# A transformer block on eight cores: the two programs joined into one, the low-rank gate products spread over a tile, and the fill matmuls at three turns taken out

### What is the reference?

```python
f = _swiglu(_rmsnorm(h, ffn1_pre_g), ffn1_w_gate, ffn1_w_up, ffn1_w_down)      # F = 2816
h = h + 0.5 * _rmsnorm(f, ffn1_post_g)
u = _rmsnorm(h, mix_pre_g)
proj = u @ w_in            # nq, nkc, nvc, nks, nvs, nkw, nvw, ngate, gq, gk, gv, gdown, gog
o_nsa = _rmsnorm(_nsa(...), nsa_out_g)     # compressed, selected and windowed attention, 4 heads
g_pre = gdown @ gla_gate_up + gla_gate_bias                  # rank 16, to 256 columns
g_log = log_sigmoid(g_pre) / 16
o_gla = _rmsnorm(_gla(gq, gk, gv, g_log), gla_out_g) * silu(gog)
h = h + _rmsnorm(concat([o_nsa, o_gla]) @ w_out, mix_post_g)
f = _swiglu(_rmsnorm(h, ffn2_pre_g), ffn2_w_gate, ffn2_w_up, ffn2_w_down)
h = h + 0.5 * _rmsnorm(f, ffn2_post_g)
h = h + _rmsnorm((p @ ple_proj) * sigmoid(h @ ple_gate), ple_post_g)
```

### Which lines change?

The second program's streams become functions (`sp_late`, `pool_late`, `act_late`, `dve_late`, `pe_late`) that are called at the end of the first program's streams; their text is otherwise moved as it was, with waits on semaphores where the end of the first program had ordered the engines. The four gate products of rank 16 (`gate_inputs`), which stood behind the tile gv 1, are issued among its chunks and those of gv 2. The 14, 4 and 8 calls of identity matmuls at the turns are taken out; those of the warm-up at the start stay. The sums and rows of norms 3 and 4 come two chunks earlier on TensorE, norm 3 is summed in two parts, ScalarE rounds kc and vc inside the loop ahead of norm 3, VectorE empties the tiles 0 to 3 one chunk earlier, and gv0 and gv1 are rounded at the tiles tok 1 and tok 2.

```diff
@@ -171,7 +171,9 @@
 
 ROUND_AT = {}
 for _u in range(U_IN, UNIT_OF["gv3"]):
-    ROUND_AT.setdefault(last_tile(_u), []).append(_u + SLOTS)
+
+    _v = {UNIT_OF["gv0"]: V_AT["tok", 1], UNIT_OF["gv1"]: V_AT["tok", 2]}.get(_u + SLOTS, last_tile(_u))
+    ROUND_AT.setdefault(_v, []).append(_u + SLOTS)
 
 
 def tile_owner(v):
@@ -605,7 +607,7 @@
     NTH = {k: n for n, k in enumerate(NORM_ORDER)}
 
 
-    PARTS = {k: [range(0, 3), range(3, 6), range(6, 8)] if k == 2 else [range(KC)] for k in NORM_ORDER}
+    PARTS = {k: [range(0, 3), range(3, 6), range(6, 8)] if k == 2 else [range(0, 4), range(4, 8)] if k == 3 else [range(KC)] for k in NORM_ORDER}
     ADDED = [(k, c) for c in range(1, KC) for k in (1, 0)] + \
             [(k, c) for k in NORM_ORDER[2:] for part in PARTS[k] for c in part[1:]]
 
@@ -1158,6 +1160,662 @@
...
+    def sp_late(sp):
+        sp.wait_ge(v_ready, len(V_TILES))
...
+    def pool_late(pool):
+        pool.wait_ge(v_ready, len(V_TILES))
+        pool.memset(qz[:, :, :, :], 0.0).then_inc(q_zeroed, 1)
...
+    def act_late(act):
...
+    def dve_late(dve):
...
+                dve.wait_ge(masks_made, 13)
...
+    def pe_late(pe_):
...
+        pe_.wait_ge(g_dve, G_SCANNED + 2)
+        pe_.wait_ge(gx_ready, 4)
+        pe_.wait_ge(cmp_kept, 4)
+        for j in range(4):
+            for i in range(4):
+                t, pair = 2 * j + i // 2, i % 2
+                mm = pe_.transpose(PS[:, 4 + j, i * P:(i + 1) * P], gx[:, pair, t * P:(t + 1) * P], ident[:, :])
+            mm.then_inc(kend_turned, 1)
+        pe_.wait_ge(mask_rounded, 1)
+        pe_.wait_ge(masks_made, 13)
+        for v in range(len(V_TILES) - 3, len(V_TILES) - 1):
+            pe_.wait_ge(*bank_emptied(v))
+        scores(0)
+        pe_.wait_ge(*bank_emptied(len(V_TILES) - 1))
+        scores(1)
...
@@ -1224,6 +1882,7 @@
             sp.wait_ge(w1_used, 2 * NW1)
             for u in range(RAW_MORE + RAWS, RAW_MORE + RAWS + 4):
                 sp_load(sp, u)
+            sp_late(sp)
 
         @block.gpsimd
         def _(pool):
@@ -1252,6 +1911,7 @@
                                pattern=[[1, P]], channel_multiplier=-1).then_inc(masks_made, 1)
             pool.wait_ge(masks_made, 12)
             pool.memset(gla_causal[0:CHUNK, CHUNK:P], 0.0).then_inc(masks_made, 1)
+            pool_late(pool)
 
         @block.scalar
         def _(act):
@@ -1323,8 +1983,8 @@
                 act_input(act, 0, c)
                 act_square(act, 3, c, fT, f_done)
                 act_square(act, 4, c, xT, x_done)
-            for n in ("kc", "vc"):
-                act_round(act, UNIT_OF[n], (f_ready, R_OUT))
+                if c in (4, 5):
+                    act_round(act, UNIT_OF[("kc", "vc")[c - 4]], (f_ready, R_OUT))
             act_sqrt(act, 3)
             act_input(act, 1, 0)
             act_sqrt(act, 4)
@@ -1367,6 +2027,7 @@
 
                     act.wait_ge(g_dve, G_SCANNED + 1)
                     act.activation(gx_, gx_, ACT.Exp, scale=1.0 / GATE_NORM).then_inc(g_act, 1)
+            act_late(act)
 
         @block.vector
         def _(dve):
@@ -1462,23 +2123,26 @@
                     dve_keep(dve, LAST, 11 + c)
             dve_input(dve, 0, KC - 1)
             dve_rest(dve, UNIT_OF["kc"])
-            for c in range(1, KC):
-                dve_add(dve, 3, c)
+            for part in PARTS[3]:
+                for c in part[1:]:
+                    dve_add(dve, 3, c)
             dve_rest(dve, UNIT_OF["vc"])
             dve_norm(dve, 3)
-            for c in range(1, KC):
-                dve_add(dve, 4, c)
+            for part in PARTS[4]:
+                for c in part[1:]:
+                    dve_add(dve, 4, c)
             for c in range(KC):
                 dve_residual(dve, 3, c)
                 if c == 1:
                     dve_norm(dve, 4)
                 if c > 0:
                     dve_input(dve, 1, c - 1)
-                for v in {4: (0, 1), 5: (2,), 6: (3,)}.get(c, ()):
+                for v in {3: (0, 1), 4: (2,), 5: (3,)}.get(c, ()):
                     empty_tile(dve, "dve", v)
             dve_input(dve, 1, KC - 1)
-            for c in range(1, KC):
-                dve_add(dve, 5, c)
+            for part in PARTS[5]:
+                for c in part[1:]:
+                    dve_add(dve, 5, c)
             for v in (4, 5):
                 bias_tile(dve, v)
             dve_norm(dve, 5)
@@ -1540,6 +2204,7 @@
                 if V_TILES[v] == ("gv", 4):
                     dve.wait_ge(g_act, 4)
                     dve.tensor_tensor(gx_, gx_, gk[:, :, :].rearrange("p a b -> p (a b)"), ALU.mult).then_inc(g_dve, 1)
+            dve_late(dve)
 
         @block.tensor
         def _(pe_):
@@ -1591,8 +2256,8 @@
                 return mm
 
 
-            NORMS_AT = {(4, 3): lambda: pe_sum_up(pe_, 3), (4, 6): lambda: pe_row(pe_, 3),
-                        (5, 2): lambda: pe_sum_up(pe_, 4), (5, 5): lambda: pe_row(pe_, 4),
+            NORMS_AT = {(4, 1): lambda: pe_sum_up(pe_, 3), (4, 4): lambda: pe_row(pe_, 3),
+                        (5, 0): lambda: pe_sum_up(pe_, 4), (5, 3): lambda: pe_row(pe_, 4),
                         (9, 0): lambda: pe_sum_up(pe_, 5), (9, 4): lambda: pe_row(pe_, 5)}
 
             def tiles_together(tiles):
@@ -1625,9 +2290,13 @@
 
                 return before
 
+            GATE_INPUTS_AT = {("gv", 1, 2): 0, ("gv", 1, 4): 1, ("gv", 1, 6): 2, ("gv", 2, 1): 3}
+
             def token_tile(dst, name, t, c0, c1, width, chunks=2):
 
                 for k in range(KC):
+                    if (name, t, k) in GATE_INPUTS_AT:
+                        gate_inputs(GATE_INPUTS_AT[name, t, k])
                     unit, kk = UNIT_OF[name + str(k // chunks)], k % chunks
                     if kk == 0:
                         pe_.wait_ge(lo_ready, rounded(unit))
@@ -1654,6 +2323,11 @@
             def gate_inputs(j):
 
                 pair, h = divmod(j, 2)
+                if j == 0:
+                    pe_.wait_ge(gd_kept, 2)
+                    pe_.wait_ge(small_loaded, 64)
+                if j == 3:
+                    pe_.wait_ge(gx_ready, 1)
                 pe_.matmul(PS[:, GPRE_BANKS[j], :], gup[:, pair * P:(pair + 1) * P], gdT[:, h * HALF:(h + 1) * HALF],
                            start=True, stop=True).then_inc(gpre_ready, 1)
 
@@ -1662,8 +2336,6 @@
                 name, i = V_TILES[v]
                 if v == len(BOTH):
                     pe_.wait_ge(rb_kept, 3)
-                    for _ in range(14):
-                        pe_.matmul(PS[:, norm_bank(4), 0:P], ident[:, :], ident[:, :], start=True, stop=True)
                     tiles_together(range(v, v + LATER_TOGETHER))
                 if len(BOTH) <= v < len(BOTH) + LATER_TOGETHER:
                     continue
@@ -1701,11 +2373,6 @@
                     compress(1)
                 if name == "tok" and i + 2 < NW1:
                     compress(i + 2)
-                if (name, i) == ("gv", 1):
-                    pe_.wait_ge(gd_kept, 2)
-                    pe_.wait_ge(small_loaded, 64)
-                    for j in range(3):
-                        gate_inputs(j)
                 if name == "gv" and i < 4:
                     compress(NW1 + 2 * i)
                     compress(NW1 + 2 * i + 1)
@@ -1717,10 +2384,6 @@
                                            tokv[:, t, TOK_AT["gdown"]:TOK_AT["gdown"] + RANK], ident[:, :])
                         if t % 4 == 3:
                             mm.then_inc(gd_turned, 1)
-                if (name, i) == ("gv", 1):
-
-                    pe_.wait_ge(gx_ready, 1)
-                    gate_inputs(3)
                 if (name, i) == ("gv", 5):
                     for n in range(2):
                         pe_.wait_ge(hid_silu, n + 1)
@@ -1729,663 +2392,7 @@
...
-    with nc.Block() as block:
...
-            for _ in range(4):
-                pe_.matmul(PS[:, 0, 0:P], ident[:, :], ident[:, :], start=True, stop=True)
             turn_set(2, u_tok, (u_tok_ready, 1))
             turn_set(3, u_tok, (u_tok_ready, 2))
...
-            for _ in range(8):
-                pe_.matmul(PS[:, 1, 0:P], ident[:, :], ident[:, :], start=True, stop=True)
             turn_set(4, h_tok, (tok_h, 3))
             turn_set(5, h_tok, (tok_h, 4))
...
+            pe_late(pe_)
```

More of the change, by code:

```diff
@@ L1158, in build, with item_width, scores_of @@
     G_SCANNED = 1 + PAIRS * SEQ // SCAN
+    ITEMS = [(SLC, hd) for hd in range(HEADS)] + [(WIN, hd) for hd in range(HEADS)] + [(CMP, 0)]
+    KEY_TILES = [(SLC, t) for t in range(NT)] + [(WIN, t) for t in range(WT0, NT)] + [(CMP, 0)]
+    PV_BANK = {SLC: 6, WIN: 7, CMP: 0}
+    BRANCH_DONE = {SLC: 4, WIN: 8, CMP: 9}
+    TURN_AFTER = {5: [0], 6: [1], 7: [2], 8: list(range(3, len(KEY_TILES)))}
+    def item_width(it):
+        return {SLC: SEQ, WIN: WINW, CMP: HEADS * CMPW}[ITEMS[it][0]]
+    def scores_of(it):
+        bank = 2 * (it % 2)
+        return PS[:, bank:bank + 2, :].rearrange("p a b -> p (a b)")
```

(154 more changed lines are left out.)

894 lines of the change are left out of this document (369 added, 525 removed).

### What does the profiler show before the change?

The page is one execution under the profiler, slowest core; times in us unless marked ns, Lnnn a source line. Parts: engine busy times, 40 slices in busy tenths (PEclk is TensorE's granted clock), DMA queues, the critical chain, the costliest instruction groups (busy, mean ns, idle before and its releaser), DMA issues. The chain is left out here.

```text
span 1064.6 us, 13108 instructions; the slowest of 8 cores (1059.1 to 1064.6 us)
## 1 busy us (share of the span) xinstructions
PE 1042.5 (98%) x4960; PEld 858.1 (81%) x4960; DVE 733.5 (69%) x1110; ACT 427.3 (40%) x684; POOL 3.6 (0%) x18
## 2 busy tenths in 40 slices
PE   8999999999999999999999999999999999989996
PEld 6878888888888888888888888888888766878885
DVE  6796856667586756667586757788623535689995
ACT  7663223232313223232313224543412544578885
POOL 0000000000000000000000000000000000000000
PEclk9999999999999999999999999999999999999998
DMA  8112111121111111121111115301453133599991
GB/s 258 41 41 78 60 40 60 40 79 40 42 58 60 60 40 60 40 80 40 43 57 60 60 40 157 120 1 67 158 168 99 50 95 131 194 297 332 326 339 52
DMA packets 32574, 108.13 MB, mean 102 GB/s; under 512 B 3688, under 2 KB 4480, under 8 KB 32256
## 3 DMA queue, kind: packets, MB, share of 16 engines
q1 hardware_dynamic: 32368, 107.25, 31.2%
q10 hardware_dynamic: 144, 0.05, 0.0%
HBM read 106.76 MB, written 0.52 MB: 101 GB/s over the span
## 5 line engine op out<-in xcount | busy, mean ns | idle before, releaser
L844 PE MATMUL PS<-x_op,r_hi 128*128 128x512 f32 x1120 | 344.8, 389 | 0.0
L844 PEld LDWEIGHTS PS<-x_op,r_hi 128*128 128x128 f32 x1120 | 210.3, 188 | 43.6
L844 PE MATMUL PS<-x_op,r_lo 128*128 128x512 f32 x560 | 217.8, 389 | 0.0
L866 PE MATMUL PS<-h_hi,r_hi 128*128 128x512 f32 x352 | 138.2, 393 | 0.8 <-ACT fT L954 0.5
L866 PE MATMUL PS<-h_lo,r_hi 128*128 128x512 f32 x352 | 137.6, 391 | 0.0
L866 PE MATMUL PS<-h_hi,r_lo 128*128 128x512 f32 x352 | 137.5, 391 | 0.0
L972 DVE TENSOR_TENSOR fT<-fT,PS 128x512 f32<-128x512 f32 x160 | 105.9, 683 | 36.9 <-PE PS L866 36.9
L844 PEld LDWEIGHTS PS<-x_op,r_lo 128*128 128x128 f32 x560 | 105.1, 188 | 21.8
L543 ACT ACTIVATE r_hi<-w_raw 128x512 fp32r<-128x512 f32 x108 | 66.7, 622 | 101.6 <-PE PS L866 87.5
L543 ACT ACTIVATE r_hi<-s_raw 128x512 fp32r<-128x512 f32 x80 | 49.2, 626 | 91.3 <-PE PS L866 33.5
L866 PEld LDWEIGHTS PS<-h_hi,r_hi 128*128 128x128 f32 x352 | 66.4, 189 | 15.8 <-ACT fT L954 0.9
(11 more groups left out here) (341 smaller groups left out, 1678.5 us busy)
## 6 DMA issues: line engine op xcount, KB each, us to landing
w_raw<-in_weights SPq DMA_DIRECT2D x112, 512.0 KB, 3.7
w_more<-in_weights SPq DMA_DIRECT2D x60, 512.0 KB, 10.9
xT<-in_xt SPq DMA_DIRECT2D x2, 2048.0 KB, 13.4
w<-in_cmp_w SPq DMA_DIRECT2D x16, 256.0 KB, 3.3
x_first<-in_xt SPq DMA_DIRECT2D x7, 512.0 KB, 10.3
early_gains<-in_early_gains SPq DMA_DIRECT2D x1, 1536.0 KB, 14.6
late_gains<-in_late_gains SPq DMA_DIRECT2D x1, 1024.0 KB, 10.6
w_raw<-in_weights SPq DMA_DIRECT2D x4, 128.0 KB, 6.0
```

Source lines behind the costliest of these rows:

```text
L844: mm = pe_.matmul(PS[:, bank, :], a, b, start=(OPENS[i] and j == 0 and s == 0), stop=(j == PAIRED - 1 and s == 2), skip_group_check=True)
L866: mm = pe_.matmul(PS[:, ring[r % 4], :], a, b, start=(c == 0 and s == 0), stop=(c == 1 and s == 2))
```

### How long did it take before?

| what | value |
|---|---|
| median of 3 runs | 1068.21 us (1065.53 to 1078.33) |
| the profiled execution's own time | 1066.34 us |
| its span, slowest core (core 1) | 1064.6 us; cores 1059.1 to 1064.6 us |
| PE (TensorE matmul) busy | 1042.5 us, 98% |
| DVE (VectorE) busy | 733.5 us, 69% |
| ACT (ScalarE) busy | 427.3 us, 40% |
| mean granted TensorE clock, by core | 0.991 to 0.997 |
| HBM read | 106.76 MB, 101 GB/s over the span |

### What happened to the run time?

New time over old: 0.9937, so faster.

The changed kernel takes 1062.6 us (median of 15 runs) against 1068.59 us for the kernel before on the same chips: the ratio is 0.9937, with a 95% interval of 0.991 to 0.9965. By the ratio that is about 6.7 us less, where 9 us had been forecast. The medians are over all 15 runs of each kernel; the ratio leaves out those in which the cores of a die ran at a markedly lower clock.

The account below looks back on a forecast made before the run. The prediction held the kernel bound by TensorE, busy 98% of the span. Its terms, 3.5 + 0.5 + 1.4 + 1.7 + 2.3 + 0.4 = 9.8 us, 9 kept, led from about 1067 to 1058 us, range 1052 to 1065 us.

Parts of the forecast that it names:

- That only gaps, fill and stretches at the low clock could be won back: Whole kernel: TensorE is busy 98% of the span, so only its gaps, fill matmuls and low-clock stretches can be won back.
- First turn, 3.5 us for fill and wait and 0.5 us of clock: First half's features to the second's: VectorE's chain starts 1.24 us sooner, winning 3.5 us of 3.9, plus 0.5 us low clock.
- The wait of 1.4 us for h_tok goes: At the tile for h_tok: ScalarE no longer rounds gv0 and gv1 ahead of it, so TensorE's 1.4 us wait goes.
- Join, 1.7 us: Where the two programs meet: 1.9 us of TensorE's idle time go, counted as 1.7 us since exponent table and keys follow.
- Low-rank products, 2.3 us: Gate products of rank 16, ending at 0.50 of the clock: spread among dense matmuls they keep the clock, about 2.3 us.
- Second turn, 0.4 us: Before the low part of the transposed tokens: only 0.48 us can go, as VectorE sets the pace; 0.4 us counted.
- Third turn, nothing: At the third turn: the fill hides behind the norm and the residual, so taking it out wins nothing.
- the way to the other side: All turns: without fill TensorE idles, the clock halves for some microseconds, moved waits stall early sums; 1072 us, no chance given.

### Why was the prediction right in its total and wrong in several of its terms?

The forecast was 9 us off a base of about 1067 us, 1058 us with a range of 1052 to 1065 us; measured were 1062.6 us, 0.63% less than before (interval 0.35% to 0.9%). The direction and the range held; the forecast gain was a third too large. The range was wide for such a gain, as it reached from 2 to 15 us less, so that it held says little for the single terms.

**The main cause of the gain** is that TensorE's queue, 98% busy, lost waits at two places. Undoing the join of the two programs alone, with everything else changed, gives back 2.8 us (mean of eight cores, 2.4 us ahead of the keys' transposes and 0.4 us behind them), and the kernel took 1065.1 us. The earlier chain of norms at the first turn, together with the fill's removal there, gives 2.6 us: the stage from the first key tile to the transposes for `h_tok` takes 84.0 us before and 81.4 us after, 82.3 us with the new order and the fill, and 86.1 us with the old order and no fill. Moving the rounding of gv0 and gv1 off ScalarE's way gives about 1 us (1.5 us when undone alone), the second turn 0.6 us. **What kept the gain below the forecast is above all the third turn**, which loses 2.2 us: with its fill put back and nothing else, the last 25 us up to the last gate matmul fall from 24.6 to 22.6 us, and the kernel took 1060.5 us.

By stage the traces add up, as means of eight cores: 2.6 us up to the transposes for `h_tok`, 1.0 us from there to those of gdown (the rounding), 2.4 us to those of the keys and 1.0 us to those of `o_tok` (low-rank products and join), 0.6 us at the second turn, and 2.2 us lost at the third, together 5.4 us, where the terms of the forecast summed to 9.8 us. Another 0.7 us come from the stretch ahead of the first key tile, which no edit touches and which varies by 1.5 us from run to run. The mean span fell by 6.0 us (1062.3 to 1056.3).

Point by point:

- *That only gaps, fill and stretches at the low clock could be won back, since TensorE is busy 98% of the span:* right. The stage of 78 us between the first and the last transposes of h2, in which the change moves none of these, repeats to 0.1 us in the means of all eight traces.
- *First turn, 3.5 us for fill and wait and 0.5 us of clock:* the mechanism was right, the size was not. From the stage's start the second half's tiles do start 3.5 us sooner on the four cores whose clock had stayed up, and 4.0 us on the others. It takes both parts of the change: with only the fills taken out, in the old order, the tiles started no sooner, and with the new order and the fill they started 2.1 us later than without it. No run takes the parts of the new order apart; on core 1 VectorE's reciprocal of the norm comes 1.7 us sooner, and by the order of its instructions most of the rest is the emptying of the first tiles one residual earlier. The step that was missed is that VectorE still makes one `u_lo` chunk for each chunk that TensorE eats: 1.25 us are given back within two tiles, around two waits of 0.25 and 0.39 us. The stage won 2.6 us. The clock was low near the sums on four cores before and on none after; it had cost these four about 0.5 us each (84.2 to 84.3 us for the stage, 83.7 to 83.8 us on the others), 0.25 us on the mean.
- *The wait of 1.4 us for h_tok goes:* right, it is gone. The stage won 1.0 us on the mean, as the wait had differed from core to core (none on one, 0.2 to 2.0 us on the others, 0.96 us in the mean), and core 5 alone had a low-clock stretch behind it.
- *Join, 1.7 us:* right in kind, too small: 2.8 us. The wait of 1.9 us was read from the core with the trace's longest span, where it was among the shortest (1.9 to 2.5 us, 2.2 us in the mean) and the clock stayed up at the border. On five of eight cores it fell there before, which cost 1.7 us on each (the stage from the keys' to o_tok's transposes takes 49.7 us on them and 48.1 us on the others).
- *Low-rank products, 2.3 us:* wrong as a term. They were held to cost the same wherever they stand, and to lose only the low clock when spread. The clock did stay up, but a product alone among split matmuls costs 1.3 us, against 0.92 us in a row of them. With the products in a row again and all else changed, the stage took 56.5 us instead of 57.5 us; with the products spread and the join undone it took 59.9 us, as before the change. The low clock of before, read from one core, was there on four of eight. The join's larger gain hides this: the two terms together were forecast as 4.0 us and came to 3.4 us.
- *Second turn, 0.4 us:* 0.6 us, and it is the fill, which stood in the way: the kernel before with only its fills taken out wins the same 0.6 us there.
- *Third turn, nothing:* this is the step that failed most. It is right that the chain through the norm and the residual, on ScalarE and VectorE, sets when TensorE goes on (the transposes of `h_tok` start 2.4 to 3.4 us after the last product without the fill, and 2.6 to 3.2 us after it with the fill). But the fill did something other than take time: it kept the clock up. Without it the clock fell near this turn on 7 of 8 cores, and a matmul behind it took 0.63 instead of 0.39 us. The prediction had named this way, for all turns, only as the way to the other side; at the third turn it is what came about.

The Trainium skill's page "TensorE: Matmul & The Clock Gate", section "Why this matters for your kernels", advises to leave no long idle gaps of TensorE between bursts of matmuls, as it then drops back to the low clock. The trace agrees where the gap is longest, 3.9 to 4.3 us with the old order of norms and no fill, where all eight cores fell. In this case the clock also fell behind shorter waits that stand among transposes and narrow products: behind 1.4 to 1.7 us for `h_tok` on four of eight cores with the rounding put back, behind 2.2 to 2.5 us at the border on five of eight in the kernel before, and at the low-rank products with no wait of TensorE in the 9 us ahead of the fall.

That the removal of fill is no gain by itself was shown most plainly by the kernel before with only its three fills taken out: 1073.3 us, 0.47% slower (interval 0.3% to 0.65%).

What stays open: how many cores fall at a given place varies between runs (at the border five of eight before, two of eight with the join undone in the changed kernel), and none of the runs tells what decides it for one core. The length of the wait alone does not: before, the clock fell on the five cores that waited 2.2 to 2.5 us and not on the three that waited 1.9 us, but with the join undone it fell on two that waited 2.0 and 2.1 us and not on six that waited 2.1 to 3.0 us.

### What carries over to other kernels?

Fill matmuls in a wait should be judged by the granted clock behind the wait on every core, not by the time they take: first close the wait with an earlier chain, then take the fill out, and keep it where the wait stays (2 us at the third turn here). Read a term of a sum on all cores: the low-clock stretch at the low-rank products, seen on the slowest core, was there on four of eight, and the one behind the border, on five of eight, did not show on it. And where the engine that feeds has no slack, a gain at the start of a stage is partly paid back in the same stage.

### What did the runs show of the hardware?

- The granted clock falls with TensorE busy all the time: in a row of 16-row fp32 products between narrow matmuls it was at 0.50 with TensorE busy for 4.00 of 4.00 us (824 to 828 us on core 1 in the kernel before), and low there on 10 of 24 cores in three traces with the row and on none of 40 in five traces with the products among dense matmuls. On all ten TensorE had no wait in the 9 us ahead of the fall.
- A plain fp32 product of 16 rows set among split (fp32r) matmuls costs 1.3 us, against 0.92 us in a row of such products: the first 512-column matmul behind it takes 0.50 instead of 0.39 us, and its successor starts 0.34 instead of 0.23 us later. The same two figures stand behind a short wait among split matmuls alone (728.76 us on core 1 of the changed kernel), so the runs do not show that the change of type is what costs.
- The border between two programs costs TensorE 1.9 to 3.0 us of waiting (24 cores in three traces), and 1.4 to 1.7 us more on each core whose clock falls behind it. ScalarE's table load of 1.28 us stands at the start of the second program's work with the border and without it; the Trainium skill's page "ScalarE: Activation LUTs", section "What ACT_TABLE_LOAD costs", gives about 1283 ns for the load itself, and the trace agrees.
